# Two more prefetch slots, a blocked output projection, a halved last quad and no clock-keeping matmuls in a two-layer mixer and mixture-of-experts kernel

**Profile.** How to read it: one execution, slowest core, us unless ns; L and a number is a source line. 1 busy time by engine, 2 the same in 40 slices (tenths; PEclk the granted TensorE clock), 3 DMA queues, 4 the chain that set the end, 5 groups by cost and what they waited for, 6 DMA issues and landing times.

```text
span 1044.0 us, 14357 instructions
## 1 busy us (share of the span) xinstructions
PE 953.1 (91%) x6196; PEld 672.3 (64%) x6196; DVE 365.4 (35%) x671; ACT 181.4 (17%) x428; POOL 14.4 (1%) x44
## 2 busy tenths in 40 slices
PE   8999999999988988897899999999999988877765
PEld 5788787888564544553548887888884744444433
DVE  2123633873244130321130416548643342211103
ACT  3140103110031110111120401121101311110102
POOL 0000000000000000000000000000000000000000
PEclk9999999999998997998999999999999989998989
DMA  9974226442559999999999142444533699999993
GB/s 269 352 267 161 81 88 235 161 180 105 199 238 373 422 424 423 424 422 424 410 269 390 57 160 81 158 165 161 202 139 143 245 422 422 422 424 422 424 422 162
DMA packets 78496, 285.78 MB, mean 274 GB/s; under 512 B 20320, under 2 KB 22368, under 8 KB 53472
## 3 DMA queue, kind: packets, MB, share of 16 engines
q1 hardware_dynamic: 78432, 284.84, 69.5%
HBM read 283.77 MB, written 1.05 MB: 273 GB/s over the span
## 4 chain that ended last, share of the span: by engine, by line
PE 75%; DMA 16%; DVE 4%; issue 2%; ACT 1%; SPq 1%; DVEq 0%; ACTq 0%
PE bank L662 29%; PE bank L722 8%; DMA area<-in_w_exp_down 8%; PE bank L949 5%; DMA ring<-in_w_exp_down 5%; PE bank L734 5%; PE bank L676 5%; PE bank L1012 4%; PE bank L1024 4%; PE bank L982 3%; DMA hT<-in_w_exp_up 3%; DVE area L1642 2%; PE bank L901 1%; PE bank L868 1%; PE bank L694 1%
## 5 line engine op out<-in xcount | busy, mean ns | idle before, releaser
L662 PE MATMUL bank<-hT,ring 128*128 128x256 f32 x1408 | 308.9, 379 | 0.0
L662 PEld LDWEIGHTS bank<-hT,ring 128*128 128x128 f32 x1408 | 266.9, 190 | 37.9 <-issue 1.9
L734 PE MATMUL bank<-ring,area 128*32 128x256 f32 x1408 | 122.5, 389 | 9.1 <-DMA hT<-in_w_exp_up 4.6
L734 PE MATMUL bank<-area 128*32 128x256 f32 x544 | 100.1, 393 | 7.6 <-DMA ring<-in_w_exp_up 5.4
L734 PEld LDWEIGHTS bank<-ring,area 128*32 128x32 f32 x1408 | 61.1, 112 | 42.6 <-issue 14.1
L722 PE MATMUL bank<-area,ring 128*128 128x256 f32 x384 | 86.5, 379 | 0.0
L1012 PE MATMUL bank<-ring,area 128*32 128x512 f32 x368 | 65.2, 662 | 19.1 <-DMA area<-in_w_exp_down 8.8
L1024 PE MATMUL bank<-area 128*128 128x512 f32 x128 | 64.3, 649 | 19.9 <-issue 19.9
L1299 DVE RECIPROCAL area<-area 128x512 f32<-128x512 f32 x24 | 80.5, 3353 | 0.8
L722 PEld LDWEIGHTS bank<-area,ring 128*128 128x128 f32 x384 | 73.0, 190 | 9.9
L982 PEld LDWEIGHTS bank<-area 128*128 128x128 f32 x512 | 61.1, 196 | 9.0 <-issue 9.0
(11 more groups left out here) (263 smaller groups left out, 827.3 us busy)
## 6 DMA issues: line engine op xcount, KB each, us to landing
ring<-in_w_in SPq DMA_DIRECT2D x48, 1024.0 KB, 9.9
ring<-in_w_exp_down SPq DMA_DIRECT2D x47, 1024.0 KB, 19.0
ring<-in_w_exp_gate SPq DMA_DIRECT2D x45, 1024.0 KB, 21.8
ring<-in_w_exp_up SPq DMA_DIRECT2D x45, 1024.0 KB, 20.5
area<-in_w_exp_gate SPq DMA_DIRECT2D x18, 1024.0 KB, 18.2
area<-in_w_exp_up SPq DMA_DIRECT2D x16, 1024.0 KB, 25.0
area<-in_w_exp_down SPq DMA_DIRECT2D x16, 1024.0 KB, 24.5
ring<-in_w_o SPq DMA_DIRECT2D x8, 1024.0 KB, 6.8
```

The source lines that it names most:

```text
L662: mm = pe.matmul(ps[:, b * T:(b + 1) * T], w[c // HC][:, c % HC, c0:c0 + P], hT[:, c, :], start=c == 0, stop=c == DC - 1)
L734: mm = pe.matmul(ps[mine, 0:FE], xe[:, c, mine], in_unit(name, l, QE * pr + e)[:, c, :], start=c == 0, stop=c == DC - 1, skip_group_check= ...
```

**Starting point.**

| | before |
|---|---|
| median of 3 runs | 1047.59 us (1046.52 to 1048.39) |
| profiled execution | 1045.74 us, span 1044.0 us |
| PE busy (matmuls) | 953.1 us, 91% |
| weight loads (PEld) | 672.3 us, 64% |
| DVE / ACT / POOL busy | 365.4 / 181.4 / 14.4 us |
| DMA | 285.78 MB, mean 274 GB/s |
| mean granted TensorE clock | 0.967 |

**Computes.**

```python
def hybrid_layer(x, ...):
    h = rms_norm(x, attn_norm)
    proj = h @ w_in                                  # 1024 x 6560
    y_a = short_conv_mixer(h_c, b_g, c_g, conv_w, w_out_conv)
    y_b = mla_mixer(c_q, c_kv, k_r, positions, q_norm, kv_norm, w_uq, w_ukv, w_out_mla)
    y_c = stick_breaking_mixer(q_sb, k_sb, v_sb, w_out_sb)
    merged = gates[:, :, 0] * y_a + gates[:, :, 1] * y_b + gates[:, :, 2] * y_c
    x = x + merged @ w_o
    h2 = rms_norm(x, ffn_norm)
    return x + hierarchical_moe(h2, ...)

def hierarchical_moe(h, ...):
    # top-1 group, then top-2 experts in it: combine is (256, 32)
    for e in range(N_EXPERTS):
        act = jax.nn.silu(hf @ w_g[e]) * (hf @ w_u[e])
        out = out + combine[:, e:e + 1] * (act @ w_d[e])

for l in range(2): x = hybrid_layer(x, ...)
return rms_norm(x, final_norm)
```

**Patch.**

- Two more spare slots for expert weights (8 instead of 6). Room comes from `xn`, the normalised copy of x, which is gone: the gather reads `xs` itself with a stride, and the row scale is gathered for each quad by a one-column matmul (`rs`) and applied where ScalarE copies the gate and up products. The ffn gain is folded into the router weights.
- The output projection goes by blocks of 256 columns and 128 tokens, 8 in all; the transposes and router products of one block run inside or after the next.
- VectorE's routing chain ranks groups and experts by comparing all pairs.
- The `z`, `pvs` and `pvm` matmuls are reordered, so that neighbours use different halves of the array's rows or columns.
- The last quad's down weights are loaded in halves of 512 columns; products, scatter, residual, squares and final norm follow by halves.
- `keep_awake` and its three calls are removed.

```diff
-AWAKE_FIRST, AWAKE_ROUTE, AWAKE_LAST = 8, 18, 16
+WO_BLOCKS = 4
-SPARES = 6
+SPARES = 8
...
 def spare_from(k, l):
-    return (("s", l, 5), ("kT", l, 3), ("pvm", l, 1), ("wo", l, 0), ("wo", l, 3), ("route", l))[k]
+    return (("s", l, 5), ("kT", l, 3), ("pvm", l, 1), ("wo", l, 0), ("wo", l, 2 * WO_BLOCKS - 1), ("route", l, 1), ("pT", l, 5), ("pT", l, 5))[k]
...
+                elif in_halves(name, i):
+                    if i < E - 1:
+                        continue
+                    for hh in range(2):
+                        cols = slice(hh * 512, (hh + 1) * 512)
+                        for e in range(E - QE, E):
+                            sp.dma_start(down_unit(name, l, e)[:, :, cols],
+                                         A["w_exp_down"][l, e].rearrange("(p c) n -> p c n", c=FC)[:, :, cols]).then_inc(half_landed[hh], 16)
+                    continue
...
-            def keep_awake(target, n):
-                for _ in range(n):
-                    mm = pe.matmul(target[:, 0:P], ident[:], ident[:], start=True, stop=True)
-                mm.then_inc(awake, 1)
...
-            keep_awake(bank[7], AWAKE_FIRST)
...
-                for j in range(6):
-                    ps = begin("z", l, j)
+                for js in ((0, 2), (1, 3), (4, 5)):
...
+                        for t in range(TT):
+                            for i in range(2):
+                                h = 4 * j + 2 * pair + i
+                                o = ps[SBD * i:SBD * i + SBD, pair * T + t * P:(pair + 1) * T]
+                                mm = pe.matmul(o, vs[:, t, h * SBD:(h + 1) * SBD], (l0, l1)[t][:, place_of(h), :],
+                                               start=t == 0, stop=t == TT - 1, skip_group_check=True)
...
+                for n in range(2 * WO_BLOCKS):
+                    k, t = n // TT, n % TT
+                    if t == 0:
+                        wait_unit(pe, "wo", l, k)
+                    ps = begin("wo", l, n)
                     for c in range(DC):
...
+                        if n and c == HC:
+                            turn_block(l, n - 1)
+                        mm = pe.matmul(ps[:, 0:WB], merged[:, c, t * P:(t + 1) * P], block_unit("wo", l, k)[:, c, :],
                                        start=c == 0, stop=c == DC - 1)
...
-                keep_awake(ps, AWAKE_ROUTE)
+                turn_block(l, 2 * WO_BLOCKS - 1)
+                route_block(l, 2 * WO_BLOCKS - 1)
...
-                                mm = pe.matmul(ps[:, cc * P:(cc + 1) * P], xn[:, t, c * P:(c + 1) * P],
+                                mm = pe.matmul(ps[:, cc * P:(cc + 1) * P], xs[:, t, c:D:DC],
                                                Pq[pr % 2][:, t, :, :], start=t == 0, stop=t == TT - 1)
...
-                    if pr == QUADS - 1:
-                        keep_awake(begin("down", l, pr, 0), AWAKE_LAST)
...
+                        for hh in range(2):
+                            pe.wait_ge(half_landed[hh], 16 * QE * (l + 1))
+                            down(l, pr, hh)
+                            for t in range(TT):
+                                scatter(l, pr, t, hh)
```

More of the change, by code:

```diff
@@ L55 @@
 GD = 4
-AWAKE_FIRST, AWAKE_ROUTE, AWAKE_LAST = 8, 18, 16
+WO_BLOCKS = 4
+WB = D // WO_BLOCKS
 MIDDLE = QUADS // 2
 MORE = T // SLOTS - 1
-CHOICE_STEPS = 11
-SMALL = 10
+CHOICE_STEPS = 12
+SMALL = 11
 CONSTS_N = 7
@@ L65 @@
 PIECE = 2048
-AREA = 17984
+AREA = 18208
+PAD = 224
 RING = 14
-SPARES = 6
+SPARES = 8
 MAGIC = 1.5 * 2.0 ** 23
+ROOT_K = 0.5 ** (1.0 / 3.0)
+ROOT_C = 3.0 * ROOT_K * ROOT_K
+TINY = 1.2e-38
+NEVER = 1e30
 TWO_PI = 2.0 * np.pi
@@ L127, in make_plan @@
                 p.add((name, l, j), "act")
-        for j in range(6):
+        for j in (0, 2, 1, 3, 4, 5):
             p.add(("z", l, j), "act")
@@ L162, in make_plan @@
         p.add(("y", l, 1, 3), "dve")
[L163 to L170, removed]
+        for n in range(2 * WO_BLOCKS):
+            if n:
+                p.place(("tr2", l, n - 1), "dve", 3 + (n - 1) % 2)
+            p.place(("wo", l, n), "dve", n % 3)
+        p.place(("route", l, 0), "dve", 5)
+        p.place(("tr2", l, 2 * WO_BLOCKS - 1), "dve", 3 + (2 * WO_BLOCKS - 1) % 2)
+        p.place(("route", l, 1), "dve", 6)
+        p.place(("rank", l), "dve", 7)
         before = [p.last[4 + j] for j in range(4)]
@@ L180, in make_plan @@
             p.add(("euT", l, q), "dve", 4)
[L181 to L184, removed]
+            for hh in range(2):
+                p.add(("down", l, q, hh), ("act", "dve")[hh], 4)
+                if q == QUADS - 1:
+                    for t in range(TT):
+                        p.place(("moe", l, 2 * t + hh), "dve", 4 + 2 * t + hh, before[2 * t + hh])
     return p
@@ L219, in unit_end @@
     if name == "wo":
-        return ("wo", l, 3)
+        return ("wo", l, 2 * i + 1)
     if name == "wu":
@@ L285, in build @@
         ring = sb("ring", [P, RING, PIECE])
+        area = sb("area", [P, AREA])
         xs = sb("xs", [P, TT, D])
         hT = sb("hT", [P, DC, T])
-        wr = [sb(f"wr{l}", [P, DC, NG + E]) for l in range(DEPTH)]
+        wr = [sb("wr", [P, DC, NG + E])] * DEPTH
         rbias = [sb(f"rbias{l}", [P, NG + E]) for l in range(DEPTH)]
         gains = [sb(f"gains{l}", [P, 2, DC]) for l in range(DEPTH)]
+        gain_cp = [sb(f"gain_cp{l}", [P, DC]) for l in range(DEPTH)]
         lgain = [sb(f"lgain{l}", [P, 3]) for l in range(DEPTH)]
@@ L448, in build @@
         flag_ready = sem("flag_ready")
+        half_landed = [sem(f"half_landed{hh}") for hh in range(2)]
+        g_ready = sem("g_ready")
+        squared = sem("squared")
+        last_ready = [sem(f"last_ready{t}") for t in range(TT)]
         fold_ready = sem("fold_ready")
@@ L490, in build, with in_halves @@
         fgain = unit("fg", DEPTH - 1)[:, 0:D]
+        def in_halves(name, i):
+            return name == "ed" and i >= QE * (QUADS - 1)
         def loads_of(name, l, i):
-            return 0 if name in ("more_g", "more_u", "more_d") else 1
+            return 0 if name in ("more_g", "more_u", "more_d") or in_halves(name, i) else 1
         def wait_unit(eng, name, l, i=0):
@@ L549, in _ @@
                     sp.dma_start(rbias[l][:, NG:], A["b_router_expert"][l].partition_broadcast(P)).then_inc(s, 16)
-                    sp.dma_start(wr[l][:, :, 0:NG], A["w_router_group"][l].rearrange("(p c) n -> p c n", c=DC)).then_inc(s, 16)
-                    sp.dma_start(wr[l][:, :, NG:], A["w_router_expert"][l].rearrange("(p c) n -> p c n", c=DC)).then_inc(s, 16)
+                    with nc.allow_non_contiguous_dma("router weights by blocks of 128 rows"):
+                        sp.dma_start(gain_cp[l][:], A["ffn_norm"][l].rearrange("(c p) -> p c", p=P)).then_inc(s, 16)
+                        sp.dma_start(wr[l][:, :, 0:NG], A["w_router_group"][l].rearrange("(c p) n -> p c n", p=P)).then_inc(s, 16)
+                        sp.dma_start(wr[l][:, :, NG:], A["w_router_expert"][l].rearrange("(c p) n -> p c n", p=P)).then_inc(s, 16)
                 if taken[n][1]:
@@ L687, in turn_x, with turn_block, route_block @@
                     mm.then_inc(pe_done, 1)
[L689 to L694, removed]
+            def turn_block(l, n):
+                k, t = n // TT, n % TT
+                wait_read(pe, "wo", l, n)
+                ps = begin("tr2", l, n)
+                for i in range(2):
+                    c = 2 * k + i
+                    mm = pe.transpose(ps[:, i * P:(i + 1) * P], xs[:, t, c * P:(c + 1) * P], ident[:])
+                mm.then_inc(pe_done, 1)
+            def route_block(l, n):
+                k, t = n // TT, n % TT
+                ps = begin("route", l, t) if k == 0 else B("route", l, t)
+                wait_read(pe, "tr2", l, n)
+                for c in range(2 * k, 2 * k + 2):
+                    mm = pe.matmul(ps[:, 0:NG + E], hT[:, c, t * P:(t + 1) * P], wr[l][:, c, :],
                                    start=c == 0, stop=c == DC - 1)
-                return mm
+                if k == WO_BLOCKS - 1:
+                    mm.then_inc(pe_done, 1)
             def turn_heads(name, l, src):
@@ L744, in turn_expert, with down, scatter @@
                 mm.then_inc(pe_done, 1)
+            def down(l, pr, hh):
+                ps = begin("down", l, pr, hh)
+                for c in range(FC):
+                    for e in range(QE):
+                        mm = pe.matmul(ps[e * SLOTS:(e + 1) * SLOTS, :],
+                                       aT[:, c, 1, e * SLOTS:(e + 1) * SLOTS],
+                                       down_unit("ed", l, QE * pr + e)[:, c, hh * 512:(hh + 1) * 512],
+                                       start=c == 0, stop=c == FC - 1, skip_group_check=True)
+                mm.then_inc(pe_done, 1)
+            def scatter(l, pr, t, hh):
+                j = 2 * t + hh
+                if pr == 0:
+                    begin("moe", l, j)
+                wait_read(pe, "sT", l, pr)
```

(136 more changed lines are left out.)

235 lines of the change are left out of this document (105 added, 130 removed).

**Predicted.** The prediction took TensorE to bound the mixers and DMA the experts. Gains of 10 us prefetch, 6 hand-over, 5 mixers and 4 tail sum to 25 us; less 3 us for the clock, it forecast 1025 us, range 1012 to 1040.

**After the run.** Slower: a run takes 1.3% more time than it did.

| | before | after |
|---|---|---|
| median | 1047.99 us (1046.52 to 1048.55, 4 runs) | 1062.64 us (1059.16 to 1063.76, 4 runs) |
| ratio to before, 95% interval | | 1.0132 (1.0107 to 1.0158) |
| span of the profiled execution | 1044.0 us | 1061.0 us |
| PE busy (matmuls) | 953.1 us | 995.5 us |
| weight loads (PEld) | 672.3 us | 741.0 us |

A forecast was written before the change was run, and what follows sets the result against it.

The forecast's parts named there:

- DMA stays the limit for most of the stage: Experts' stage: the first quad takes 27.3 us against 29.8 us for its 12.6 MB, so DMA keeps limiting.
- Two more pieces at hand: Start of the experts: two more 1.05 MB pieces lie ready, saving 5 us per layer at 422 GB/s, 10 us in all.
- The hand-over from mixers to experts: Last projection piece to gather: smaller blocks, fewer routing steps and no normalised copy save 3 us per layer, 6 us in all.
- Pairing halves of the array: Mixers: z, pvs and pvm cost about 5 us each per layer; pairing saves 2 to 3 us per layer, 5 us together.
- The tail: End of the kernel: half of products and scatter run before the last piece lands, and the norm is split; 4 us less.
- The clock: TensorE runs slow near gaps and the fillers are gone; mostly hidden in layer 1, less in layer 0 and tail; 3 us charged.
- half clock after the routing gap: TensorE at half clock through much of two layer 0 quads and the tail: about 30 us more, 1053 us; slower given 0.06.

**Why the prediction was wrong.**

The main cause of the slower time: the gather now loads its stationary operand from every eighth column of x, 32 bytes apart. A weight load of 128 x 128 float32 then takes 335 ns instead of 192, a quad's gather 7.52 us instead of 3.57, and a quad 25.05 us instead of 21.3. With the gather made contiguous and nothing else changed (its products are then of permuted data), the new kernel took 1036.65 us, 1.1% less than the kernel before; with the stride alone put into the kernel before, that took 1070.62 us against 1049.02.

Point by point:

- The step that failed: "DMA stays the limit for most of the stage". It compared the old quad of 27.3 us with 29.8 us for a quad's bytes and carried that quad over to the new kernel. The gather was priced as unchanged, although the change moves its operand from a dense copy to a strided view. Eight quads a layer at 3.95 us are 31.6 us of TensorE. The comparison of one quad with its bytes would have missed this even with the right price, since 25.05 us is still under 29.8: part of the pieces lie ready when the stage starts (in layer 1 of before, 409 GB/s over 201.95 us are 82.6 MB, of 100.7 for all eight quads). An estimate for the whole of layer 0's stage puts the bytes moved in it (GB/s times length) against 422 GB/s: before, 212.6 us of transfer in a stage of 216.2; after, 208.6 us in a stage of 232.3. In layer 0 TensorE then set the pace, with no DMA on the chain of waits, and the experts took 232.3 us instead of 216.2. In layer 1 the gaps in which TensorE had waited for DMA (24.0 us in all in this stage before, none after) took most of it up: its experts took 199.8 us instead of 202.0, and 197.6 with the contiguous gather, so the stride cost 2.3 us of the 4.4 that the rest of the change brought there.
- Two more pieces at hand, forecast at 10 us: right in mechanism and size where DMA was the limit: with the contiguous gather, going from eight spare slots back to six cost 9.5 us. In the kernel after, TensorE was the limit in layer 0; what two slots are worth there was not shown, as the strided gather was not run with six.
- The hand-over from mixers to experts, forecast at 6 us: mis-sized. From the first projection product to the first gather layer 0 went from 40.61 to 40.46 us. In layer 1 it went from 41.44 (784.54 to 825.98) to about 40 us (the first projection load is at 803.7, the gather at 843.66). The block products do end closer to the gather, 6.8 us ahead of it (304.94 to 311.77) instead of 10.5 (297.01 to 307.47). But transposes and router products that used to fill that gap now stand inside the projection, which lasts 33.6 us instead of 30.2. Of this, 1.5 us are its first 24 records, slow in this run as said under the clock; with the contiguous gather the stretch in layer 0 took 38.93 us, so the gain there was 1.7 us at best. No run changed this part alone.
- Pairing halves of the array, forecast at 5 us: mis-sized. `z` went from 3.83 to 2.89 us. The products of probabilities and values (`pvs`, `pvm`) took 2.81 us each before and 2.75 after, not the 5 us that the prediction took them for. Their matmuls already overlapped in the kernel before: four records of 256 columns took 0.43 us in its chain, where the projections of the mixers took 0.22 us for each. The three groups together gained about 1 us per layer. In layer 0 the plan also gave the first projection block the bank of the mixer product just before it, so that TensorE waited 2.7 us for VectorE to read it, and the mixers became 1.6 us longer.
- The tail, forecast 4 us shorter, became 1.5 us longer (16.07 to 17.53 us). TensorE came to each half of the last down weights after it had landed: the last two transfers, issued at 1034.9 and 1036.2 us, took 9.5 to 10.9 us to land, so all had landed by 1047.1, and the second half's products start at 1048.09. What whole pieces would have cost here was not run. The work now goes in halves, which no run undid alone: two groups of products and two scatters of 1.9 to 2.0 us each, each scatter behind a copy by ScalarE (L1282, 0.61 us) or VectorE (L1744, 0.68 us). The chain of waits of after:

```profile
1043.47 1.97 PE bank L785 x16
...
1046.20 1.97 PE bank L798 x4
1048.17 0.02 issue
1048.19 0.70 DVE xs L1334
...
1048.91 0.73 ACT area L1288 x2
...
1049.67 0.69 DVE xs L1742
1050.36 0.61 DVE area L1744
...
1051.11 1.97 PE bank L798 x4
```

  VectorE's copy of the second half (L1744) stands in its queue behind the residual add and a norm product of the first half, which wait for the scatter and for ScalarE's squares. The second scatter starts 2.9 us after the end of the first (1048.17 to 1051.11): TensorE runs the second half's products until 1050.01 and then waits 1.1 us for the copy. Even with the contiguous gather, where the last up weights were the last DMA on the chain, the tail took 17.5 us (1017.92 to 1035.4).
- The clock, charged with 3 us: too much for what the missing fillers cost, and not the reason. The start became 2.8 us longer. Of this, 1.7 us are the first products (15.67 us against 13.97 with fillers); the rest is mostly the first piece, which landed 1.15 us later (at 10.43 us instead of 9.28). The first 24 records of layer 0's projection took 6.95 us against 5.42 with all fillers back, at a granted clock of 0.50 from 272 to 274 us, just after TensorE had waited 2.7 us. But they also took 5.42 us in the kernel with the contiguous gather, which has no fillers, the same wait of 2.7 us and a granted clock of 1.00 from 272 to 274 us, so these 1.5 us are not the fillers'. Putting all fillers back brought no net gain: it took the kernel to 1066.41 us, not down. The way to end slower that the prediction named, half clock after the routing gap, is refuted by that run and by the granted clock of layer 0's experts, which rose from 0.92 to 0.96 (mean of the kernel 0.967 to 0.978).

**What to carry to other kernels.**

Where a change drops a dense copy and reads the source with a stride, price the new operand before anything else: for the gather's stationary operand in float32, neighbours 8 bytes apart cost next to nothing here (3.76 us a gather against 3.57), and 16 bytes apart cost 70% more load time (329 ns against 192, 7.34 us a gather). A slower load turned a stage that DMA had limited (29.8 us of bytes against 21.3 us of TensorE work per quad, with a stock of loaded pieces at the start) into one that TensorE limits (25.05 us a quad, layer 0). Price a gain from prefetch by what limits the new kernel, not the old one: two slots were worth 9.5 us here with the contiguous gather, and with the strided one their worth was not shown. Whether splitting the last transfer pays was not shown either; against its gain stand the extra copies out of the banks (a wait of TensorE of 0.8 us and one of 1.1 us in the tail of after).

**What the runs showed of the hardware that was not expected.**

In the gather, a strided weight load in float32 has two prices, not a slope: 192 to 196 ns at 4 and 8 bytes between elements, 329 to 335 ns at 16 and 32 bytes.

The price of a stride is not the same in every instruction. The transposes of x (x as one operand, an identity as the other, one record each) read the same columns, every eighth; those of the new blocks read neighbouring columns. Their weight loads, every eighth column first (kernel before), then neighbours (kernel after); the third line is a transpose of a 96-column source in the kernel before:

```profile
L686 PEld LDWEIGHTS bank<-ident,xs x64: 186/192/226, 5.4 to 816.3; 128*128 128x128 f32 x64
```

```profile
L718 PEld LDWEIGHTS bank<-ident,xs x32: 138/140/144, 277.9 to 837.5; 128*128 128x128 f32 x32
```

```profile
L704 PEld LDWEIGHTS bank<-ident,area x64: 123/126/128, 166.5 to 690.4; 128*96 128x96 f32 x64
```

The load of the third is 128 x 96, the shape of the source and not of the 128 x 128 identity, so the operand that a transpose loads is its source. With x strided by 32 bytes that load takes 192 ns instead of 140: the stride costs 52 ns there, against 143 ns in the gather. In the chain of waits it does not show, at 0.11 us a record both times (every eighth column in before, then neighbours in after):

```profile
805.14 0.89 PE bank L686 x8
```

```profile
278.26 0.22 PE bank L718 x2
```

Why the same stride costs the load of a transpose less than that of the gather stays open.
